# Moving code transfers, a split and two weight loads between the gate expansion and the expert loop

## The chip, the cores and the metric

One core of a Trainium2 chip. The metric is the device time of one execution in microseconds; the median of three runs stands for a kernel. The engines are named as in the profile: PE is TensorE, with PEld for its weight loads, DVE is VectorE, ACT is ScalarE, POOL is GpSimd, SP is SyncE, which here only issues transfers.

## The reference

The computation is two layers of a transformer over 128 context and 512 latent tokens of width 1024 (five tiles of 128 tokens). Each layer has a token mixer and then an expert layer (PEER) with 16384 experts, of which each token uses 16 in each of 8 heads:

```python
sv, si = lax.top_k(sc, PEER_TOPK)
cand = (sv[:, :, 0, :, None] + sv[:, :, 1, None, :]).reshape(t, PEER_HEADS, PEER_TOPK * PEER_TOPK)
...
top_v, top_p = lax.top_k(cand, PEER_TOPK)
experts = jnp.take_along_axis(cidx, top_p, axis=-1)
gates = jax.nn.softmax(top_v, axis=-1).astype(h.dtype)
...
act = jax.nn.gelu(jnp.einsum('cd,chkd->chk', xc, u_tab[ec]), approximate=False)
return jnp.einsum('chk,chkd->cd', gc * act, v_tab[ec])
```

## The kernel before

The expert layer is computed in two ways at once. For token tiles 0 and 1 the u and v rows of the chosen experts are gathered by POOL (`gather`, 512 indirect transfers per layer, each of one row per token) and multiplied on the DVE. For tiles 2 to 4 all experts are computed densely on TensorE: 64 blocks of 256 experts, an up product with u, gelu, a multiplication with a dense gate matrix, a down product with v. Each float32 matrix is split into a high and a low part and multiplied in three products, so each weight load (1 MB, 128 x 2048 floats, in a ring of four slots) is first split: the high part by ACT (`split_hi`, line 1723), the low part by the DVE (`split_lo`, line 2412, in place in the ring).

**The expansion.** The dense gate matrix comes from a code per token: the DVE selects the experts of a tile (`pick`) and writes 32 code rows (`coded`, line 2320), which SP stores to memory and reads back transposed in two halves (`code_turn`, line 680; the three buffers `codeT`, line 323, lie in ring slots 2, 1 and 3). TensorE then works through 32 quads of four tokens (`expand_tile`, line 1315): two compares of a quad's code with a match table into two PSUM banks, both made one-hot (`one_hot`, line 1729: both by ACT in the first two of these tiles; in the last of them one by the DVE, line 2495), then four small products and a copy by ACT into `stg` (`quad_out`). ACT stores each half tile (`store_half`), except for the last half, which SP stores in three pieces (`store_gates`). Tiles 2, 3 and 4 are called first, second and third tile here. The exponentials of a selection are taken by ACT between two quads of the tile before (`exp_best`, after quad 17), and the DVE waits for them in `chosen`. The first split of the loop's weights stands on ACT ahead of the third tile, with its low part on the DVE ahead of that tile's first one-hot; the second split on ACT stands between two quads, at n = 24 (line 1773).

**The loop.** It runs in turns of two blocks, 32 turns a layer, in four phases of eight turns (u rows of tile 0, v rows of tile 0, u and v rows of tile 1). PE's order is up 0, up 1, down 0, up 2, down 1, and so on. ACT takes the gelu of a block, a split, the high part of the gated block, a split. The DVE (`two_blocks`, line 2447) takes sixteen gathered rows per turn, and between them, for each block, the multiplication with the gates (`weigh`), two splits and the low part of the gated block.

**SP's queue** (lines 699 to 754) issues, in program order and behind waits of its own: the four first weight loads (`PEER` to `PEER + 3`, in the order 0, 2, 1, 3) with the code turns between, the gate stores, the gate loads `load_g` (384 KB for a block), the fifth weight load (`PEER + RING`), and in a loop the others with the gate loads between. Ahead of the fifth load stands a wait for the last gate store (`g_stored[1]`, line 727); `load_g` of the third block and later ones reads what that store wrote. POOL starts the first four gathers behind the stores of the first half tiles, and the others behind the stores `g_early` and `g_front` too (line 816).

Of the kernel before, what the change touches and what calls it, by code (L numbers as in the profile page):

```python
# [121 lines left out]
QUADS = P // 4  # L122
N_QUAD = ND * QUADS
CODE = 32
CODE_AT = (2, 1, 3)
BEST_AFTER = (17, 17)
N_SPLIT = 2 * NB
PARAM_DMAS = 4
# [51 lines left out]
def layer_at(l, per_layer, n):  # L180

    return l * per_layer + n


def trunk(nc, weights, u_rows, v_rows, consts, match_in, x_in, cond, bcol, rows, lnrows, cache_k, cache_v, x_wait,
          y, new_dk, new_dv, new_gk, new_gv, gate_matrix, gate_splits, code_rows):
    ctx = ExitStack()
    with ctx:
# [8 lines left out]
        def at(name, shape, offset, dt=F32):  # L197

            size = 1
            for s in shape:  # L200
                size *= s
            size = size // 2 if dt == BF16 else size
            assert offset + size <= slab_floats, (name, offset, size)
            t = nc.alloc_sbuf_tensor_at(name, [P] + list(shape), dt, offset=slab_at + 4 * offset)
            return t, offset + -(-size // 8) * 8
# [114 lines left out]
        assert t <= o  # L320
        cand_at = o
        code, _ = at("code", [CODE, P], cand_at, BF16)
        codeT = [at(f"codeT{n}", [P // 4, P], ring_at + CODE_AT[n] * SLOT, BF16)[0] for n in range(ND)]
        cand, o = at("cand", [8, 256], o)
        pairs, t = at("pairs", [HEADS, PAIRS], cand_at)
        whole, t = at("whole", [11, P], t, U32)
# [280 lines left out]
        def _(sp):  # L607
# [29 lines left out]
            with sp.Fori(0, LAYERS) as l:  # L637
# [52 lines left out]
                def expanded(t):  # L690

                    sp.wait_ge(match_full, layer_at(l, 2 * N_QUAD, 2 * QUADS * (t + 1)))

                def store_gates(b0, b1, done):

                    sp.dma_start(gate_matrix.rearrange("b p (g n) -> p b g n", g=2 * ND)[:, b0:b1, 2 * ND - 1, :],
                                 stg[:, 1, b0:b1, :, :].rearrange("p b j t -> p b (j t)")).then_inc(done, 16)

                sp.wait_ge(q_full, layer_at(l, N_Q, Q_DONE[3]))
                load(l, PEER)  # L700
                code_turn(0)
                code_turn(1)
                sp.wait_ge(sc_full, layer_at(l, NT, NT))
                expanded(0)
                load(l, PEER + 2)
                code_turn(2)
                expanded(1)
                load(l, PEER + 1)
                expanded(2)
                load(l, PEER + 3)  # L710
                sp.wait_ge(quad_ready, layer_at(l, N_QUAD, N_QUAD))
                store_gates(0, EARLY, g_early)
                store_gates(EARLY, NB // 2, g_front)
# [10 lines left out]
                load_g(1, 1)  # L724
                store_gates(NB // 2, NB, g_stored[1])
                sp.wait_ge(h_full, layer_at(l, 2 * NB, 2))
                sp.wait_ge(g_stored[1], layer_at(l, 16 * ND, 16 * ND))
                load(l, PEER + RING)
                with sp.Fori(0, NB // 2 - 2) as i:
                    for u in range(4):  # L730

                        b2 = u // 2
                        if u % 2 == 0:
                            sp.wait_ge(h_full, l * (2 * NB) + i * 4 + 2 * (b2 + 2))
                        else:
                            sp.wait_ge(v_full, l * NB + i * 2 + (b2 + 1))
                        sp.dma_start(ring[:, (RING + 1 + u) % RING, :],
                                     weights[bass.ds(l * PER_LAYER + i * 4 + (PEER + RING + 1 + u), 1)]
                                     .rearrange("o p f -> (o p) f")
                                     ).then_inc(slot_full[(RING + 1 + u) % RING], 16)  # L740
                        if u % 2 == 0:
                            sp.wait_ge(weighed, l * NB + i * 2 + (b2 + 1))
                            load_g(i * 2 + (2 + b2), b2)

# [653 lines left out]
        def _(act):  # L1398
# [18 lines left out]
            with act.Fori(0, LAYERS) as l:  # L1417
# [337 lines left out]
                                  stg[:, half, :, :, :].rearrange("p b j t -> p b (j t)")).then_inc(g_stored[half], 16)  # L1755

                for t in range(ND):
                    if t == ND - 1:
                        split_hi(0, 0)
                    for n in range(QUADS + 1):  # L1760
                        if n < QUADS:
                            if t < ND - 1:
                                one_hot(t, n, 0)
                            one_hot(t, n, 1)
                        if n:
                            quad_out(t, n - 1)
                        if n == 16 or n == 32 and t < ND - 1:
                            store_half(t, n // 16 - 1)
                        if t == 1 and n == 24:
                            act.wait_ge(sc_full, layer_at(l, NT, NT))  # L1770
                            nc.scalar.copy(hT_hi[:, :, :], hT[:, :, D0:T]).then_inc(hhi_ready, 1)
                        if t == 2 and n == 24:
                            split_hi(1, 0)
                        if t < ND - 1 and n == BEST_AFTER[t]:
                            exp_best(t + NS + 1, set_b)
# [50 lines left out]
        def _(dve):  # L1826
# [16 lines left out]
            with dve.Fori(0, LAYERS) as l:  # L1843
# [568 lines left out]
                def split_lo(s, n):  # L2412

                    dve.wait_ge(hi_ready, l * N_SPLIT + n + 1)
                    tt(ring_lo[:, s, :], ring[:, s, :], ring_hi[s][:, :].bitcast(F32), ALU.subtract).then_inc(split_ready, 1)  # L2415
# [68 lines left out]
                    for h in range(2):  # L2484
                        nc.vector.bn_stats(stats[:, t, h, :], x[:, t, 512 * h:512 * h + 512])

                split_lo(0, 0)
                dve.wait_ge(code_away, 16 * (l * ND + ND))
                for n in range(QUADS):


                    s = l * N_QUAD + (ND - 1) * QUADS + n
                    dve.wait_ge(match_full, 2 * s + 1)
                    dve.wait_ge(quad_full, s - 1)
                    ts_(hot_final[n % 2][:, 0, :, :].rearrange("p k n -> p (k n)"), bank(4), 0.0, None, ALU.max
                        ).then_inc(matched_a, 1)
# [181 lines left out]
```

## Time and profile before

| | |
|---|---|
| median of 3 runs | 4387.84 us (4379.69 to 4390.81) |
| profiled execution | 4387.16 us, span 4385.4 us |
| busy: PE, PEld | 4059.1 us (93%), 3577.9 us (82%) |
| busy: DVE, POOL, ACT | 3257.8 us (74%), 1990.5 us (45%), 1558.0 us (36%) |
| transfers | 1208.76 MB, mean 276 GB/s |

Shares over the whole span mix the token mixer, the expansion and the loop, so the rows below are taken by stretch. In the first layer the expansion begins at 905.91 us of the span and the loop's first gathered row follows some 160 us later; in the second layer the loop begins at about 3235 us. In a line of the timeline the first number is the start in microseconds from the start of the span, the second the duration, and the bracket at the end is how long the engine had been idle and what released it.

### The profile page before, as it was taken

Reading aid. Unit: us, or ns where it says so; the run is one execution under the profiler, and the core shown is the slowest. Engines: PE = TensorE matmul, PEld = TensorE weight load, DVE = VectorE, ACT = ScalarE, POOL = GpSimd, SP = SyncE. Lnnn points to the kernel's source line nnn. Section 1 sums busy time; section 2 is a strip of 40 time slices with the busy share of each in tenths; the row PEclk is TensorE's granted clock in tenths of the full one; section 3 lists DMA queues with packets and bytes.
Section 4 is the critical chain, followed back from the end, with each engine's and each line's share of the span. In section 5 each row is a group of like instructions: output and inputs, shape, how many; then the busy total and the mean of one; then the engine's idle time right before and its main releaser. Section 6 shows DMA issues by size and latency. Waiting matters only on the chain.

```text
span 4385.4 us, 66686 instructions
## 1 busy us (share of the span) xinstructions
PE 4059.1 (93%) x24156; PEld 3577.9 (82%) x24196; DVE 3257.8 (74%) x5675; ACT 1558.0 (36%) x2356; POOL 1990.5 (45%) x1105
## 2 busy tenths in 40 slices
PE   7999999888999999999889999997879999999996
PEld 6967889767998889988679677897669988899895
DVE  2436246885999999999952562478749999999998
ACT  3246222276333332333232552222853333233331
POOL 2210300001787778877522013000028877788784
PEclk9999999999999999999989999998989999999998
DMA  5411655448999999999834026453689999999996
GB/s 234 150 69 40 240 220 193 164 142 262 409 398 385 398 380 386 403 386 395 346 150 161 30 96 251 173 221 137 174 270 393 400 386 395 370 398 401 387 394 239
DMA packets 369413, 1208.76 MB, mean 276 GB/s; under 512 B 52288, under 2 KB 150640, under 8 KB 303152
## 3 DMA queue, kind: packets, MB, share of 16 engines
q1 hardware_dynamic: 130896, 580.43, 34.9%
q0 software_dynamic: 151328, 553.25, 32.6%
q10 hardware_dynamic: 86976, 72.35, 5.0%
q8 instruction: 120, 1.97, 0.2%
q14 instruction: 93, 0.76, 0.1%
HBM read 1089.79 MB, written 116.13 MB: 275 GB/s over the span
## 4 chain that ended last, share of the span: by engine, by line
PE 32%; DVE 25%; POOL 16%; DVEq 9%; issue 8%; DMA 5%; ACT 4%; another core or an unknown queue 1%; ACTq 0%; SPq 0%; POOLq 0%
POOL got_a L823 8%; PE PS L848 8%; POOL got_b L823 8%; DVE acc L2445 6%; PE PS L874 5%; PE PS L875 4%; PE PS L876 4%; DVE ring_lo L2415 4%; DVEq L2437 3%; DVE spare L2445 3%; DVEq L2422 3%; ACT hot L1737 2%; PE PS L852 2%; DMA ring<-weights 2%; PE PS L1033 2%
## 5 line engine op out<-in xcount | busy, mean ns | idle before, releaser
L1727 ACT CAST ring_hi<-ring 128x2048 fp32r<-128x2048 f32 x256 | 489.9, 1914 | 1305.7 <-DMA ring<-weights 1304.6
L874 PE MATMUL PS<-hT_hi,ring_hi 128*128 128x384 f32 x2048 | 687.0, 335 | 16.9 <-ACT act_g L1782 15.4
L876 PE MATMUL PS<-hT_hi,ring_lo 128*128 128x384 f32 x2048 | 686.9, 335 | 0.0
L875 PE MATMUL PS<-hT_lo,ring_hi 128*128 128x384 f32 x2048 | 686.3, 335 | 0.0
L874 PE MATMUL PS<-ring_hi,W_hi 128*128 128x512 f32 x1536 | 609.8, 397 | 58.5 <-DVE W_lo L2431 58.5
L875 PE MATMUL PS<-ring_lo,W_hi 128*128 128x512 f32 x1536 | 607.0, 395 | 0.0
L876 PE MATMUL PS<-ring_hi,W_lo 128*128 128x512 f32 x1536 | 607.0, 395 | 0.0
L2415 DVE TENSOR_TENSOR ring_lo<-ring,ring_hi 128x2048 fp32r<-128x2048 f32 x256 | 585.0, 2285 | 22.6 <-ACT ring_hi L1727 22.6
L823 POOL DMA_INDIRECT got_a<-u_rows,sidx x256 | 453.6, 1772 | 279.1 <-DMA gate_matrix<-stg 174.8
L823 POOL DMA_INDIRECT got_a<-v_rows,sidx x256 | 446.0, 1742 | 111.6 <-issue 54.6
L823 POOL DMA_INDIRECT got_b<-u_rows,sidx x256 | 432.8, 1691 | 121.6 <-issue 72.2
L823 POOL DMA_INDIRECT got_b<-v_rows,sidx x256 | 409.2, 1599 | 126.6 <-issue 63.4
L874 PEld LDWEIGHTS PS<-hT_hi,ring_hi 128*128 128x128 f32 x2048 | 385.5, 188 | 22.9 <-issue 18.1
L874 PEld LDWEIGHTS PS<-ring_hi,W_hi 128*128 128x128 f32 x1536 | 293.6, 191 | 126.9 <-DVE W_lo L2431 56.1
L875 PEld LDWEIGHTS PS<-hT_lo,ring_hi 128*128 128x128 f32 x2048 | 385.3, 188 | 4.8
L876 PEld LDWEIGHTS PS<-hT_hi,ring_lo 128*128 128x128 f32 x2048 | 385.4, 188 | 0.0
L794 POOL TENSOR_TENSOR ring_lo<-ring,mhi 128x2048 fp32r<-128x2048 f32 x24 | 114.8, 4782 | 556.3 <-ACT mhi L1551 556.3
L876 PEld LDWEIGHTS PS<-ring_hi,W_lo 128*128 128x128 f32 x1536 | 292.7, 191 | 62.4
L875 PEld LDWEIGHTS PS<-ring_lo,W_hi 128*128 128x128 f32 x1536 | 293.4, 191 | 58.9
L2442 DVE SCALAR_TENSOR_TENSOR got_a<-got_a,hT 128x1024 f32<-128x1024 f32 x256 | 305.6, 1222 | 34.6 <-issue 18.3
L2442 DVE SCALAR_TENSOR_TENSOR got_b<-got_b,hT 128x1024 f32<-128x1024 f32 x256 | 302.7, 1218 | 3.7 <-DMA got_b<-u_rows,sidx 3.7
L876 PE MATMUL PS<-in_hi,hT_lo 128*128 128x256 f32 x880 | 250.4, 285 | 0.0
(393 smaller groups left out, 8332.7 us busy)
## 6 DMA issues: line engine op xcount, KB each, us to landing
ring<-weights SPq DMA_DIRECT2D x410, 1024.0 KB, 7.8
G<-gate_matrix SPq DMA_DIRECT2D x128, 384.0 KB, 9.3
gate_matrix<-stg ACTq DMA_DIRECT2D x10, 4096.0 KB, 16.7
gate_splits<-mhi ACTq DMA_DIRECT2D x24, 1024.0 KB, 10.4
gate_splits<-ring_lo SPq DMA_DIRECT2D x24, 1024.0 KB, 10.1
ring_lo<-gate_splits SPq DMA_DIRECT2D x24, 1024.0 KB, 7.5
mhi<-gate_splits SPq DMA_DIRECT2D x24, 1024.0 KB, 4.8
code_rows<-code SPq DMA_DIRECT2D x6, 1024.0 KB, 7.7
```

The source lines that it names most:

```text
L794: nc.gpsimd.tensor_tensor(slot_lo_at(n), slot_at(n), mhi[g % 2][:, :].bitcast(F32), ALU.subtract).then_inc(mlo_ready, 1)
L823: pool.indirect_dma_start(out=got[n % GB], out_offset=None, in_=u_rows[:, :] if phase % 2 == 0 else v_rows[:, :], in_offset=bass.IndirectO ...
L848: last = mm(out, a, b, start=(n == 0), stop=(n == len(pairs) - 1))
L874: mm(out, a_hi, b_hi, start=first, stop=False)
L875: mm(out, a_hi, b_lo, start=False, stop=False)
L876: return mm(out, a_lo, b_hi, start=False, stop=final)
L1727: nc.scalar.copy(ring_hi[s][:, :], ring[:, s, :]).then_inc(hi_ready, 1)
L2415: tt(ring_lo[:, s, :], ring[:, s, :], ring_hi[s][:, :].bitcast(F32), ALU.subtract).then_inc(split_ready, 1)
L2422: dve.drain()
L2437: dve.drain()
L2442: stt(b3, b3, 1.0, hs, ALU.mult, ALU.mult, accum_out=pick16[:, c:c + 1]).then_inc(got_used, 1)
L2445: stt(sums[c % 4], b3, weight16[:, c:c + 1], sums[c % 4], ALU.mult, ALU.add).then_inc(got_used, 1)
```

## The change

Four moves, all in the stretch from the selection to the start of the loop:

- `code_turn(0)` goes ahead of the first weight load, behind a wait for the query product that frees ring slot 2 alone.
- The third tile's codes are read back into the room of the code table itself (`cand_at`), no longer into ring slot 3. The fourth weight load (`PEER + 3`) no longer waits for the end of the third tile and is issued behind `code_turn(2)`.
- The first split leaves the place ahead of the third tile: its ACT part stands behind the fifth step of that tile (n = 4), its DVE part ahead of the one-hot of n = 10.
- The wait for the last gate store moves from ahead of the fifth load to ahead of the third gate load, in the loop; the fifth and the sixth load stand ahead of it now.

```diff
-CODE_AT = (2, 1, 3)
+CODE_AT = (2, 1)
...
-        codeT = [at(f"codeT{n}", [P // 4, P], ring_at + CODE_AT[n] * SLOT, BF16)[0] for n in range(ND)]
+        codeT = [at(f"codeT{n}", [P // 4, P], ring_at + CODE_AT[n] * SLOT, BF16)[0] for n in range(NS)]
+        codeT.append(at("codeT_final", [P // 4, P], cand_at, BF16)[0])
...
+                sp.wait_ge(q_full, layer_at(l, N_Q, Q_DONE[1]))
+                code_turn(0)
                 sp.wait_ge(q_full, layer_at(l, N_Q, Q_DONE[3]))
                 load(l, PEER)
-                code_turn(0)
                 code_turn(1)
                 sp.wait_ge(sc_full, layer_at(l, NT, NT))
                 expanded(0)
                 load(l, PEER + 2)
                 code_turn(2)
+                load(l, PEER + 3)
                 expanded(1)
                 load(l, PEER + 1)
-                expanded(2)
-                load(l, PEER + 3)
                 sp.wait_ge(quad_ready, layer_at(l, N_QUAD, N_QUAD))
...
                 sp.wait_ge(h_full, layer_at(l, 2 * NB, 2))
-                sp.wait_ge(g_stored[1], layer_at(l, 16 * ND, 16 * ND))
                 load(l, PEER + RING)
...
                         if u % 2 == 0:
+                            if u == 0:
+                                sp.wait_ge(g_stored[1], layer_at(l, 16 * ND, 16 * ND))
                             sp.wait_ge(weighed, l * NB + i * 2 + (b2 + 1))
                             load_g(i * 2 + (2 + b2), b2)
...
                 for t in range(ND):
-                    if t == ND - 1:
-                        split_hi(0, 0)
                     for n in range(QUADS + 1):
...
+                        if t == ND - 1 and n == 4:
+                            split_hi(0, 0)
...
-                split_lo(0, 0)
                 dve.wait_ge(code_away, 16 * (l * ND + ND))
                 for n in range(QUADS):
+                    if n == 10:
+                        split_lo(0, 0)
```

## Rows read from the trace of the kernel before

**Rows 1.** part 4 of the page: chain that ended last, shares by engine

```profile
PE 32%; DVE 25%; POOL 16%; DVEq 9%; issue 8%; DMA 5%; ACT 4%; another core or an unknown queue 1%; ACTq 0%; SPq 0%; POOLq 0%
```

**Rows 2.** busy time by stretch: PE, PEld, DVE, ACT, POOL; clock, DMA share, GB/s

```profile
3235.00:3280.00 45.00, 28.67 (x134) 25.90 (x135) 18.67 (x26) 9.68 (x10) 18.67 (x14) 0.83 1.03 361
...
3280.00:3506.00 226.00, 226.00 (x1148) 206.88 (x1148) 213.06 (x280) 73.46 (x68) 188.89 (x106) 1.00 1.00 392
```

**Rows 3.** timeline of SP's queue (start, duration, transfer): code stores, both layers

```profile
892.63 0.33 SPq L684 DMA_DIRECT2D code_rows<-code  x1
...
3061.48 0.33 SPq L684 DMA_DIRECT2D code_rows<-code  x1
```

**Rows 4.** the code store's line (six issues, L684): landing times

```profile
DMA to landing us min/median/max: 7.2/7.7/8.5
```

**Rows 5.** timeline of the DVE: end of the first codes; wait for exponentials

```profile
888.17 1.09 DVE L2342 TENSOR_TENSOR code<-bits,code 128x896 bf16<-128x896 uint32 x1
...
936.10 0.29 DVE L2289 TENSOR_REDUCE pm<-pw 128x8 f32<-128x128 f32 x1 [7.40 <-ACT pw L1649]
...
3058.56 1.09 DVE L2342 TENSOR_TENSOR code<-bits,code 128x896 bf16<-128x896 uint32 x1
```

**Rows 6.** timeline of PE, first layer: first compares of first and second tile

```profile
905.91 0.63 PE L1300 MATMUL PS<-match,codeT 128*128 128x512 bf16 x1 [13.94 <-DMA codeT<-code_rows]
...
959.75 0.39 PE L1300 MATMUL PS<-match,codeT 128*128 128x512 bf16 x1 [1.80 <-ACT hot L1737]
```

**Rows 7.** timeline of all engines: hand-over to the third tile, first layer

```profile
1011.57 1.90 ACT L1727 CAST ring_hi<-ring 128x2048 fp32r<-128x2048 f32 x1 [0.53 <-ACT stg L1747]
...
1013.50 2.29 DVE L2415 TENSOR_TENSOR ring_lo<-ring,ring_hi 128x2048 fp32r<-128x2048 f32 x1 [10.74 <-ACT ring_hi L1727]
...
1015.71 0.68 DVE L2495 TENSOR_SCALAR hot_final<-PS 128x512 f32<-128x512 f32 x1
...
1016.45 1.03 PE L1300 MATMUL PS<-match,codeT 128*128 128x512 bf16 x2 [5.60 <-DVE hot_final L2495]
...
1023.01 0.59 PE L1300 MATMUL PS<-match,codeT 128*128 128x512 bf16 x2
```

**Rows 8.** timeline of the DVE: quads 23 to 25 of the third tile

```profile
1050.38 0.69 DVE L2495 TENSOR_SCALAR hot_final<-PS 128x512 f32<-128x512 f32 x1 [0.63 <-PE PS L1300]
...
1051.71 0.69 DVE L2495 TENSOR_SCALAR hot_final<-PS 128x512 f32<-128x512 f32 x1 [0.63 <-PE PS L1300]
...
1054.64 0.69 DVE L2495 TENSOR_SCALAR hot_final<-PS 128x512 f32<-128x512 f32 x1 [2.24 <-PE PS L1300]
```

**Rows 9.** timeline of SP and ACT: fifth and sixth load, second layer

```profile
3268.02 0.34 SPq L609 DMA_DIRECT2D ring<-weights  x1
...
3276.86 1.90 ACT L1727 CAST ring_hi<-ring 128x2048 fp32r<-128x2048 f32 x1 [25.23 <-DMA ring<-weights]
...
3280.63 1.90 ACT L1727 CAST ring_hi<-ring 128x2048 fp32r<-128x2048 f32 x1 [1.10 <-DMA ring<-weights]
```

**Rows 10.** timeline of PE: first down and third up product, both layers

```profile
1084.02 0.80 PE L874 MATMUL PS<-ring_hi,W_hi 128*128 128x512 f32 x1 [4.33 <-DVE W_lo L2431]
...
1097.40 0.48 PE L874 MATMUL PS<-hT_hi,ring_hi 128*128 128x384 f32 x1 [3.35 <-ACT act_g L1782]
...
3256.17 0.79 PE L874 MATMUL PS<-ring_hi,W_hi 128*128 128x512 f32 x1 [3.92 <-DVE W_lo L2431]
...
3279.29 0.66 PE L874 MATMUL PS<-hT_hi,ring_hi 128*128 128x384 f32 x1 [12.09 <-ACT act_g L1782]
```

**Rows 11.** timeline of the DVE: twelfth row and end of gathering, both layers

```profile
1101.77 1.22 DVE L2442 SCALAR_TENSOR_TENSOR got_a<-got_a,hT 128x1024 f32<-128x1024 f32 x1 [1.44 <-DMA got_a<-u_rows,sidx]
...
2165.61 1.23 DVE L2475 TENSOR_TENSOR acc<-acc 128x1024 f32<-128x1024 f32 x1 [0.32 <-issue]
...
3281.58 1.22 DVE L2442 SCALAR_TENSOR_TENSOR got_a<-got_a,hT 128x1024 f32<-128x1024 f32 x1
...
4344.92 1.23 DVE L2475 TENSOR_TENSOR acc<-acc 128x1024 f32<-128x1024 f32 x1 [0.32 <-issue]
```

## What the change should do to the time

> **What bounds the kernel now.** I read the chain of the page first. The reader sees that no engine owns it [rows 1]: it changes engine from stage to stage, so an edit has to be priced in its own stage. Next come the stretches [rows 2]. In the first 226 us of the second layer's main loop the TensorE is busy in all of them; the DVE has 12.9 us of slack there and the DMA engines are full. The 45 us before that are different: the TensorE works 28.67 of them at a granted clock of 0.83, and the DMA share is 1.03. So the loop is bound by TensorE with little to spare elsewhere, and its start is bound by transfers. The expansion ahead of it runs at the pace of the ScalarE's copies, once codes are there. The four edits touch only those two stretches, the expansion and the start of the loop, once per layer. The profiled run took 4387.16 us against a median of 4387.84 (span 4385.4); I work from 4387.16 and correct nothing for 0.7.
>
> **Codes of the first tile ahead of the weight load.** TensorE's first compare waits 13.94 us for the codes in the first layer [rows 6]. The DVE ends the codes at 888.17 + 1.09 = 889.26, but SP issues their store only at 892.63; in the second layer 3059.65 and 3061.48 [rows 3, 5]. In between SP waits for the last query product and issues the 1 MB load. Moved ahead, the store starts 3.3 and 1.8 us earlier. The store itself lands in 7.2 to 8.5 us [rows 4]; the slow ones are those right behind the weight load, so I take off another 1.2 and 1.1. That gives 4.5 + 2.9 = 7.4 us. The step moves one store and two loads past one weight load, and that load now starts some 6 us later (7.2 of landing and the two issues, less the 3.3). Its consumer is the first split at 1011.57 [rows 7], over 100 us on, so this costs nothing; without that cover it would cost the 6 us. SP now waits for the codes ahead of that load, with nothing else queued behind that is near due.
>
> Does the gain survive to the second tile? Its codes need the DVE, which could be last there. But the DVE sits idle 7.40 us in that tile's selection, until the ScalarE reaches the exponential at quad 17 of the first tile [rows 5]. An earlier first tile moves that exponential, and so the DVE and the second codes, by the same amount. I keep the 7.4. Bounds: 0 (the second codes come last) and 8.
>
> **Third codes in the code table's room.** This frees ring slot 3, so the fourth weight load (1 MB) leaves before the third tile rather than at its end. Its megabyte then moves while the third tile is expanded, when SP has only the second load to issue. At the loop's start the DMA engines are full: 1.049 MB at 361 GB/s [rows 2] is 2.9 us out of a queue that holds the gate stores, the gate loads and, by them, the gathers. The first down product waits 4.33 us and 3.92 us for what comes through that queue [rows 10], so 2.9 us fit. The trace has no run without that megabyte; bounds 0 and the 3.77 us that one load takes behind another [rows 9].
>
> **First split between quads.** At the hand-over to the third tile the ScalarE's split (1011.57), the DVE's (1013.50, 2.21 us to the next start) and the DVE's first copy (1015.71) stand in a row, and TensorE is idle 5.60 us [rows 7]. Taken away, what remains is a hand-over like the one to the second tile, 1.80 us [rows 6]: 3.8 us back. The first compares after the long idle also run longer, 1.03 us against 0.59, and the fifth starts 6.56 us after the first, where four periods of 1.32 [rows 8] are 5.28. After 1.80 us of idle the compares of the second tile show no such slow start (0.39 for one), so another 1.28 comes back. What is paid: the other ScalarE split already stands between quads, and there one period is 2.93 instead of 1.32, 1.61 us [rows 8]. The DVE's split has no twin; it takes 2.21 us of an engine that idles 0.63 per quad, so 1.58. Net 3.8 + 1.28 - 3.19 = 1.9 per layer, 3.8 in all. Bounds per layer: 0.6 (the slow start stays) and 5.1 (both splits vanish in slack).
>
> **Fifth load ahead of the gate wait.** In the second layer SP holds the fifth load until the last gate store has landed, 3268.02; it is in use at 3276.86, 8.84 us on [rows 9]. The ScalarE stands in line for it with the gelu of the second block behind, and TensorE idles 12.09 us for that gelu [rows 10]. Now the load is issued as soon as the first up product has freed its slot, but behind the 2 MB store in the same queue. Rows 9 show what being next in SP's queue is worth: the sixth load, issued right behind the fifth, is usable 3.77 us after it. So the fifth comes 3.77 instead of 8.84 us after the store: 5.1 us, and with the store itself 2.9 earlier, 8.0. The ends are 2.9 (the order changes nothing) and 12.09 + 2.9 = 15.0 (not held by the store at all). The Trainium skill, "DMA: Bandwidth & Descriptors", section "Queues, rings and completion order", says that each DMA engine consumes a ring's descriptors in ring order and that SP owns one ring per engine; by that the load cannot overtake the store, which is the case I take. The 3.77 us between the fifth and the sixth load agree.
>
> In the first layer TensorE loses only 3.35 us at the same place [rows 10], and the DVE is late too: its twelfth row waits 1.44 us for a gather [rows 11]. Pulling two loads (the sixth moves along, since the wait now stands behind it) into a full DMA gives the gathers less. The store being 2.9 us earlier helps them; up to 5.1 us of load traffic at their side takes half of its time back or all of it. I take 1.5 us; bounds 2.9 - 5.1 = -2.2 and 2.9 + 3.35 = 6.3. The moved wait itself is passed every second block, long satisfied, on an SP that has nothing late behind it; only the third gate load stands there, as it did.
>
> **Does the loop keep it?** The two layers are an experiment of their own. The twelfth row starts at 1101.77 and 3281.58, the end of the gathering (first sum of the last mix) at 2165.61 and 4344.92 [rows 11]: 1063.84 and 1063.34 us apart, although from the first down to the third up product they took 13.38 and 23.12 us [rows 10]. A shift ahead of that row passes through.
>
> **Sum.** 7.4 + 3.8 + 8.0 + 1.5 = 20.7 us: 4387.16 - 20.7 = 4366.5, call it 4367.
>
> **Rivals.**
> (a) The start returns nothing: what the pulled loads gain is taken from the gathers in both layers, and only 7.4 + 3.8 = 11.2 stays, 4376. For it: DMA share 1.03 [rows 2] and the first layer's gather waits. Against: in the second layer the DVE's twelfth row waited for no gather. The Trainium skill, "Trainium Kernel Development and Optimization", section "Key Constraints", says that transfers issued from SP, ScalarE and GpSimd share the same 16 DMA engines and interleave; by that this rival holds wherever a transfer is last, and the share of 1.03 agrees.
> (b) The fifth load is not held back by the store: 7 us more in the second layer, 4360. For it: nothing in the trace; against it, the 3.77 us spacing.
> (c) The code edit does not do what it says: the second tile's codes become the last wait and the 7.4 us come back there, 4374. Against: the DVE's 7.40 us of idle.
> (d) Slower: the gathers never catch up. If each of the 32 turns that gather u rows (two phases of eight turns in each of two layers) lost the 1.44 us that one row lost [rows 11], the loop would grow by 46 us: 4413. It decides from the point where a turn's rows come later than the DVE's slack, 12.9 us in 226. Against: the two layers' equal 1063 us.
> (e) All edits lie under other waits: 4387.
>
> **How the numbers follow.** Forecast 0.50; (a) 0.17, (b) 0.15, (c) 0.12, (d) 0.04, (e) 0.02. A change of 0.3% (13.2 us, to 4374.7) is about what a measurement of this kernel can tell from none. Faster by more: nearly all of the forecast (0.475) and of (b) (0.15), half of (c) and a third of (a), together 0.75. Slower: (d), 0.04. The rest, 0.21, is within 0.3%. The range reaches from 4355, the forecast with the better ends of the first layer's start (4.8 more) and of the splits (6.4 more), to 4379, which takes in (a) and (c) with some loss; it leaves out (d), (e) and the tails of the others.
>
> **What would show it.** Codes: first compare about 4.5 and 2.9 us earlier against the last query product, and the DVE's idle before the exponential's consumer shorter by as much. Split: no 5.60 us idle at the third tile, but two stretched periods, near quads 5 and 10. Fourth load: the first gate store lands sooner and the first down product waits under 2 us. Fifth load: TensorE's 12.09 us shrink to about 7, and the fifth split follows the store by about 4 us. I am wrong if the first tile's gain is gone at the second tile, if the twelfth row starts later than before against the first up product, or if the loop after it is longer than 1064 us.

## The result, and the profile after

The changed kernel takes 4355.47 us (median of 4 runs, 4349.21 to 4356.58) against 4383.76 us (4 runs, 4379.53 to 4390.81) before, a ratio of 0.9929 (95% interval 0.9915 to 0.9943): 28 us less by the medians, 31 by the ratio. The forecast was a gain of 20.7 us. So the direction was right and the gain a third to a half larger than forecast. The profiled run of after took 4349.21 us (span 4347.4), the fastest of its four; profile against profile the difference is 38.0 us, of which 7 to 10 belong to the two runs and not to the change.

The stretches that answer [rows 2], the start of the second layer's loop and what follows it (after the length: busy time of PE, PEld, DVE, ACT and POOL, granted clock, DMA share, GB/s):

```profile
3206.00:3251.00 45.00, 36.29 (x185) 34.05 (x186) 28.39 (x37) 14.83 (x14) 26.72 (x18) 0.92 1.04 378
3251.00:3477.00 226.00, 226.00 (x1147) 205.94 (x1146) 211.94 (x282) 71.92 (x67) 191.05 (x109) 1.00 1.01 399
```

TensorE works 36.29 of the first 45 us where it worked 28.67; the stretch after it is as before, and the DMA engines are full in both (shares 1.04 and 1.01). The change edits nothing in the loop but the place of the gate wait.

SP's queue and the first compares, the answers to [rows 3, 5, 6], timeline of after, first layer, then second:

```profile
888.60 0.33 SPq L685 DMA_DIRECT2D code_rows<-code  x1
893.43 1.75 SPq L689 DMA_DIRECT2D codeT<-code_rows  x2
895.44 2.00 SPq L610 DMA_DIRECT2D ring<-weights  x1
...
898.29 0.63 PE L1302 MATMUL PS<-match,codeT 128*128 128x512 bf16 x1 [7.25 <-DMA codeT<-code_rows]
...
928.43 0.29 DVE L2291 TENSOR_REDUCE pm<-pw 128x8 f32<-128x128 f32 x1 [0.41 <-ACT pw L1651]
...
3042.22 0.33 SPq L685 DMA_DIRECT2D code_rows<-code  x1
3047.05 1.86 SPq L689 DMA_DIRECT2D codeT<-code_rows  x2
...
3051.88 0.63 PE L1302 MATMUL PS<-match,codeT 128*128 128x512 bf16 x1 [7.02 <-DMA codeT<-code_rows]
```

The store leaves as the codes end and the read back is issued 4.83 us later in both layers, so the store had landed by then; in [rows 4] none landed in less than 7.2. TensorE waits 7.25 instead of 13.94 us. The DVE's idle ahead of the exponential's consumer, 7.40 us in [rows 5], is down to 0.41: the cover that lets the second tile follow the first is used up almost to the end.

The hand-over to the third tile, first layer, timeline of TensorE, the answer to [rows 7, 8]:

```profile
1003.70 0.39 PE L1302 MATMUL PS<-match,codeT_final 128*128 128x512 bf16 x1 [0.66 <-DVE hot_final L2498]
1004.47 0.39 PE L1302 MATMUL PS<-match,codeT_final 128*128 128x512 bf16 x1 [0.38 <-ACT hot_final L1739]
...
1012.70 0.39 PE L1302 MATMUL PS<-match,codeT_final 128*128 128x512 bf16 x1 [1.44 <-ACT hot_final L1739]
...
1020.42 0.61 PE L1302 MATMUL PS<-match,codeT_final 128*128 128x512 bf16 x2 [1.16 <-DVE hot_final L2498]
```

The 5.60 us are gone; the two splits show as two waits inside the tile, 1.44 and 1.16 us, near quads 5 and 10.

The start of the loop, the answer to [rows 9 to 11]. First SP, TensorE and ScalarE in the second layer, then the DVE's twelfth row and the end of the gathering in both layers:

```profile
3213.95 0.48 SPq L697 DMA_DIRECT2D gate_matrix<-stg  x1
3214.78 13.69 SPq L610 DMA_DIRECT2D ring<-weights  x1
3228.90 0.34 SPq L737 DMA_DIRECT2D ring<-weights  x1
3234.35 0.33 SPq L718 DMA_DIRECT2D G<-gate_matrix  x1
...
3224.36 0.50 PE L876 MATMUL PS<-ring_hi,W_hi 128*128 128x512 f32 x1 [1.43 <-DVE W_lo L2433]
3240.09 0.66 PE L876 MATMUL PS<-hT_hi,ring_hi 128*128 128x384 f32 x1 [7.27 <-ACT act_g L1784]
...
3237.65 1.90 ACT L1729 CAST ring_hi<-ring 128x2048 fp32r<-128x2048 f32 x1 [17.85 <-DMA ring<-weights]
...
1088.41 1.23 DVE L2444 SCALAR_TENSOR_TENSOR got_a<-got_a,hT 128x1024 f32<-128x1024 f32 x1 [0.72 <-DMA got_a<-u_rows,sidx]
2149.81 1.23 DVE L2477 TENSOR_TENSOR acc<-acc 128x1024 f32<-128x1024 f32 x1 [0.32 <-issue]
...
3242.38 1.22 DVE L2444 SCALAR_TENSOR_TENSOR got_a<-got_a,hT 128x1024 f32<-128x1024 f32 x1
4306.97 1.23 DVE L2477 TENSOR_TENSOR acc<-acc 128x1024 f32<-128x1024 f32 x1 [0.32 <-issue]
```

The third gate load is issued once the last gate store has landed (3234.35), and the fifth load is in use 3.3 us after that, not 8.84. TensorE's 12.09 us are 7.27, the 3.92 are 1.43. From the twelfth row to the end of the gathering it takes 1061.40 and 1064.59 us.

Stage by stage, each a difference of two rows (us, first and second layer; the third tile is counted from its first compares, 1010.26 and 3181.16 before and 1002.45 and 3156.20 after, to the first up product, 1062.78, 3235.33, 1052.27 and 3206.01):

| stage | before | after | gain, both layers | forecast |
|---|---|---|---|---|
| codes' end to first compare | 16.65, 15.22 | 9.71, 9.69 | 12.5 | 7.4 |
| first compare to third tile | 104.35, 106.29 | 104.16, 104.32 | 2.2 | 0 |
| third tile | 52.52, 54.17 | 49.82, 49.81 | 7.1 | 3.8 |
| first up product to twelfth row | 38.99, 46.25 | 36.14, 36.37 | 12.7 | 9.5 |
| twelfth row to end of gathering | 1063.84, 1063.34 | 1061.40, 1064.59 | 1.2 | 0 |
| all else | | | 2.3 | 0 |

All three edited stages gave more than forecast. Two profiles can't say how much of that is the change. The experiments apply one edit at a time, and each of them is a further profile of the stages that it leaves alone.

### The profile page after: what moved, and what is told of

Same layout as the page of the kernel before. It is cut to its first block, busy times and chain, and to the rows that moved or that the text cites. A ratio compares the mean times of both kernels' runs of the same rounds, so it can differ in the third digit from the quotient of the medians.

```text
span 4347.4 us, 66684 instructions
## 1 busy us (share of the span) xinstructions
PE 4046.8 (93%) x24156; PEld 3563.9 (82%) x24196; DVE 3258.3 (75%) x5675; ACT 1558.2 (36%) x2356; POOL 1998.4 (46%) x1105
## 3 DMA queue, kind: packets, MB, share of 16 engines
q0 software_dynamic: 151328, 553.25, 32.7%
## 4 chain that ended last, share of the span: by engine, by line
PE 32%; DVE 26%; POOL 15%; DVEq 9%; issue 8%; ACT 5%; DMA 4%; ACTq 0%; another core or an unknown queue 0%; SPq 0%; POOLq 0%
PE PS L850 8%; POOL got_a L825 8%; POOL got_b L825 7%; DVE acc L2447 6%; PE PS L876 5%; DVE ring_lo L2417 5%; PE PS L877 5%; PE PS L878 5%; DVEq L2439 3%; DVE spare L2447 3%; DVEq L2424 3%; ACT hot L1739 3%; DMA ring<-weights 3%; PE PS L854 2%; PE PS L1035 2%
```

## The experiments

**The codes alone.**

```diff
+                sp.wait_ge(q_full, layer_at(l, N_Q, Q_DONE[1]))
+                code_turn(0)
                 sp.wait_ge(q_full, layer_at(l, N_Q, Q_DONE[3]))
                 load(l, PEER)
-                code_turn(0)
                 code_turn(1)
```

> Of the change only the first tile's code turn ahead of the weight load. Theory 1 (the gain is that of the mechanism named, but a store with no weight load ahead of it lands sooner than the 7.2 us that the forecast took): the codes' end to TensorE's first compare falls from 16.65 and 15.22 us to 9.7 us in both layers, since the store then lands 4.8 us after its issue as in the changed kernel; nothing is given back later; 12.5 us in all, 4371. Theory 2 (the forecast's size, 4.5 + 2.9): 12.2 us from the codes to the first compare, 4376. Theory 3 (the second tile's codes come last): the first compare is early, the first up product is not; 4384.

Measured: 4369.95 us against 4382.01, ratio 0.9959 (0.9943 to 0.9974). Codes' end to first compare: 9.31 and 9.35 us instead of 16.65 and 15.22; first compare to third tile 104.57 and 104.70, where the kernel before has 104.35 and 106.29. Theory 1: the gain comes whole in both layers and none of it goes at the second tile.

**The fourth load alone** (third codes in the code table's room, `load(l, PEER + 3)` behind `code_turn(2)`).

> Of the change only the third codes in the code table's room, with the fourth weight load ahead of the third tile. Theory 1 (its megabyte leaves the queue ahead of the gate stores): the gate stores at the tile's end land some 4 us sooner (4.5 instead of 8.8 us to the gate load's issue), the first up product to the twelfth row is 2.9 us shorter in both layers (36.1 and 43.3 us instead of 38.99 and 46.25), 5.8 us in all, 4378. Theory 2 (the start of the second layer is set by the fifth load, which stays behind the gate wait): the first layer gains 2.9, the second nothing, 4381. Theory 3 (the early load runs into the third tile's codes or the gate stores of ScalarE): the third tile's first compare later by up to 3.8 us a layer, 4384 or more.

Measured: 4384.41 us, 0.9993 (0.9982 to 1.0004): nothing. First up product to twelfth row 44.74 and 45.90 us. Timeline of SP and, last, ScalarE, first layer:

```profile
1071.51 0.45 SPq L697 DMA_DIRECT2D gate_matrix<-stg  x1
1094.74 0.34 SPq L610 DMA_DIRECT2D ring<-weights  x1
...
1103.62 1.90 ACT L1727 CAST ring_hi<-ring 128x2048 fp32r<-128x2048 f32 x1 [26.55 <-DMA ring<-weights]
```

What moved in that stretch (columns as in the result's first rows):

```profile
1071.51:1094.74 23.23, 17.44 (x88) 15.36 (x87) 15.57 (x20) 3.12 (x3) 16.61 (x12) 0.97 1.04 358
```

The gate store leaves 7.9 us after the first up product (11.1 and 10.4 in the kernel before) but needs 23.2 us to land. The gathers are let go 2 to 3 us earlier too, and POOL starts 12 of them in that stretch: at 358 GB/s 8.3 MB moved, of which the store is 2. That the gathers are what holds it up is read from this one stretch and not tested by a run of its own. The fifth load still stands behind that landing. The first gate load did come sooner (its multiplication 11.64 us after the first up product against 14.87), and the time went into the wait for the fifth load. Theory 2 was nearest, but not even the first layer gained.

**The split alone** (ScalarE's part at n = 4, the DVE's at n = 10).

> Of the change only the first split between the quads of the third tile. Theory 1 (the hand-over cost more than was forecast because TensorE runs its compares slowly for two to three quads after the 5.6 us of idle in the second layer): the last first-compare of the second tile to the first up product falls from 52.52 and 54.17 us to 49.8 in both layers, 7.1 us in all, and to 9 if the second tile of the second layer, 2.0 us longer before, gains too; 4375 to 4377. Theory 2 (the forecast): 1.9 a layer, 50.6 and 52.3 us, 4380. Theory 3 (the extra came with the earlier codes and not with the split): the second layer keeps its slow quads, 1.9 in the first layer, none in the second, 4382.

Measured: 4377.65 us, 0.9983 (0.9972 to 0.9995), and 49.82 and 49.83 us for the third tile, as theory 1 has it (the row that the expectation starts from is the third tile's own first compare). What makes the hand-over dear is seen in its first quads, from the third tile's first compares to those of its sixth quad: kernel before in both layers, with a row each for the matmuls right behind the idle, then after (columns as above; the clock is third from the end):

```profile
1010.26:1023.01 12.75, 7.10 (x43) 5.76 (x42) 5.66 (x6) 6.83 (x10) 0.00 (x0) 0.87 1.05 319
3181.16:3195.56 14.40, 8.75 (x44) 6.92 (x42) 5.66 (x6) 7.03 (x10) 0.00 (x0) 0.76 1.05 317
...
1016.45:1018.99 2.54, 2.54 (x10) 2.12 (x11) 0.69 (x1) 0.60 (x1) 0.00 (x0) 0.50 1.06 298
...
3187.40:3192.40 5.00, 5.00 (x20) 4.19 (x21) 1.38 (x2) 1.78 (x3) 0.00 (x0) 0.50 1.05 295
```

```profile
1002.45:1009.56 7.11, 6.02 (x44) 4.80 (x42) 3.46 (x5) 5.04 (x9) 0.00 (x0) 1.00 1.02 314
3156.20:3163.31 7.11, 6.01 (x44) 4.80 (x42) 3.46 (x5) 5.04 (x9) 0.00 (x0) 1.00 1.01 354
```

After 5.60 us of idle TensorE runs at the lower of its two levels (a granted clock of 0.50, 1.2 instead of 2.4 GHz) for a part of the stretch, and that part differs: the same matmuls take 7.10 or 8.75 us, and 6.02 without the idle. The profiles of the five kernels that keep the old split show ten third tiles, four of 52.5 to 52.6 us and six of 54.0 to 54.2; the nine profiles with the new one show 49.81 to 49.85 eighteen times.

**The fifth load alone** (the gate wait moved behind the sixth load).

> Of the change only the gate wait moved behind the fifth and the sixth load. Theory 1 (the load leaves behind the store in the same queue): in the second layer the fifth split follows the store by 3 to 4 us instead of 8.84, up product one to the twelfth row 5 to 7 us shorter (39 to 41 instead of 46.25), in the first layer no gain (38.99 within 1.5), 4378. Theory 2 (the pulled loads take the time from the gathers and from the gate loads): the second layer gains 2 to 3, the first loses 2, 4383. Theory 3 (not held back by the store): 12 us in the second layer, 4372.

Measured: 4381.74 us, 0.9994 (0.9984 to 1.0003). First up product to twelfth row 40.62 and 39.52 us. The fifth split comes 30.39 and 33.00 us after the first up product, but now the gathers are late. Timeline of the DVE, first layer:

```profile
1090.41 1.23 DVE L2443 SCALAR_TENSOR_TENSOR got_b<-got_b,hT 128x1024 f32<-128x1024 f32 x1 [1.43 <-DMA got_b<-u_rows,sidx]
1093.49 1.23 DVE L2443 SCALAR_TENSOR_TENSOR got_b<-got_b,hT 128x1024 f32<-128x1024 f32 x1 [1.84 <-DMA got_b<-u_rows,sidx]
1095.63 1.23 DVE L2443 SCALAR_TENSOR_TENSOR got_a<-got_a,hT 128x1024 f32<-128x1024 f32 x1 [0.90 <-DMA got_a<-u_rows,sidx]
1098.65 1.23 DVE L2443 SCALAR_TENSOR_TENSOR got_a<-got_a,hT 128x1024 f32<-128x1024 f32 x1 [1.79 <-DMA got_a<-u_rows,sidx]
1100.15 0.99 DVE L2426 TENSOR_TENSOR wtmp<-act_g,G 128x768 f32<-128x768 f32 x1 [0.27 <-issue]
```

The multiplication with the second block's gates (last line) waits for nothing of TensorE or ScalarE: four rows in a row ahead of it waited for their gathers. The second layer's stage came as theory 1 has it, but in the time nothing can be told.

**Fourth and fifth load together.**

> Of the change only the fourth load ahead of the third tile and the gate wait behind the fifth and sixth load, the two edits that meet at the start of the loop; each alone moved the time from the first up product to the twelfth row little (44.74 and 45.90 us, 40.62 and 39.52 us, against 38.99 and 46.25 before). Theory 1 (the twelfth row is the later of two paths, that of the fifth load and that of the gathers; each edit shortens one): both together give 36 to 37 us in both layers as in the changed kernel, 12 us less than before in all, 4370. Theory 2 (the parts add, as in the forecast): by the two runs alone about 42 to 43, no gain, 4382; by the forecast's own terms 36.1 to 37.5 in the first and 38.3 in the second layer, 9.5 us less, 4372.5, and then the two layers differ. Theory 3 (the changed kernel's short start comes from the earlier codes or the moved split): 40 us or more.

Measured: 4375.75 us, 0.9978 (0.9967 to 0.9988), with 36.15 and 37.71 us from the first up product to the twelfth row. DVE and ScalarE, first layer:

```profile
1094.75 1.90 ACT L1728 CAST ring_hi<-ring 128x2048 fp32r<-128x2048 f32 x1 [17.42 <-DMA ring<-weights]
...
1097.45 0.96 DVE L2426 TENSOR_TENSOR wtmp<-act_g,G 128x768 f32<-128x768 f32 x1 [6.56 <-ACT act_g L1783]
```

The fifth split comes 31.43 us after the first up product, no sooner than with the fifth load alone, but the DVE has its rows and waits for the gelu. So the stage ends with the later of two paths: the fifth load's, which the gate wait held, and the gathers', which wait for the gate stores that the fourth load held up. Each edit shortens one path; only both shorten the stage. For the second path POOL shows it: the first gather that waits for these stores starts 13.3 us after the first up product with the fifth load alone, in both layers, and 9.9 and 10.4 us after it with both.

The run's number doesn't tell theory 1 from the forecast's own terms in theory 2: 36.15 and 37.71 us and 9 us of time fit those as well. What speaks against adding is the two runs with one edit each. Their stages, 45.32 and 40.07 us on average, add up to no gain on the 42.51 us of the kernels that have neither edit, and both together take 36.93. By the times alone it isn't clear: the two ratios with one edit multiply to 0.9987, which still lies within the interval of the run with both.

**A load between the code store and its read back** (changed kernel; `load(l, PEER)` with its wait goes inside `code_turn(0)`, behind the store).

> The changed kernel with the first weight load issued between the first code store and the two transfers that read it back (SP still waits there for the store to land). Theory 1 (a load costs what stands behind it in SP's queue): the store lands in 4.8 us as in the changed kernel, the read back lands later by the load, so the codes' end to the first compare grows from 9.7 us by 2 to 4 us a layer; 4360. Theory 2 (a load in flight slows the store too, whichever was issued first, since both share the DMA engines): the store lands in 7 to 8.5 us, 13 us from the codes to the first compare, 4362. Theory 3 (by the time of the read back the load is through): no change, 4355.

Measured: 4358.21 us, 0.9934 (0.9917 to 0.9951); codes' end to first compare 10.81 and 10.86 us. SP and TensorE, first layer:

```profile
888.98 0.33 SPq L685 DMA_DIRECT2D code_rows<-code  x1
891.76 0.33 SPq L610 DMA_DIRECT2D ring<-weights  x1
893.83 2.91 SPq L691 DMA_DIRECT2D codeT<-code_rows  x2
...
899.76 0.63 PE L1302 MATMUL PS<-match,codeT 128*128 128x512 bf16 x1 [8.19 <-DMA codeT<-code_rows]
```

The store lands in 4.85 us although the megabyte is issued 2.8 us behind it; what is issued behind the load, the read back, takes 1.1 us longer to the compare (5.93 against 4.86). That is theory 1, though under the 2 to 4 us that it gave: here the store paid nothing for the load behind it and the read back 1.1 us for the load ahead of it. Whether the read back pays for its place in the queue or for sharing the DMA engines with a load still under way, this run can't tell. In the time the 2 us can't be told.

**The fifth load ahead of the last gate store** (changed kernel, `store_gates(NB // 2, NB, g_stored[1])` moved behind `load(l, PEER + RING)`).

> The changed kernel with the fifth load issued ahead of the 2 MB store of the last half tile instead of behind it. Theory 1 (the load is held back by the store ahead of it in its queue): the fifth split, 30.6 and 31.6 us after the first up product, comes at 20 to 24 us, TensorE's wait before the third up product (7.27 us in the second layer) goes; the twelfth row is then the gathers', 34 to 36 us instead of 36.1 and 36.4; the third gate load and its multiplication come later by no more than the time of one load; 1 to 2 us a layer, 4352. Theory 2 (store, load and gathers share the engines and the place in the queue means little): the fifth split stays at 29 to 31 us, no change, 4355. Theory 3 (the store now comes last): the third block's gates are late, TensorE waits there up to 4 us a layer, 4360.

Measured: 4357.69 us, 0.9934 (0.9918 to 0.9951). ScalarE's splits of the fifth and the sixth load and TensorE's second down product, first layer:

```profile
1068.46 1.90 ACT L1729 CAST ring_hi<-ring 128x2048 fp32r<-128x2048 f32 x1 [3.78 <-DMA ring<-weights]
1092.37 1.90 ACT L1729 CAST ring_hi<-ring 128x2048 fp32r<-128x2048 f32 x1 [21.24 <-DMA ring<-weights]
...
1096.05 0.79 PE L876 MATMUL PS<-ring_hi,W_hi 128*128 128x512 f32 x1 [10.01 <-DVE W_lo L2433]
```

The fifth split comes 16.6 us after the first up product instead of 31, the twelfth row 30.4 and 30.3 us after it, and all of it is given back: the store now stands ahead of the sixth load, whose split comes 40.5 us after the first up product instead of 34.4. ScalarE and the DVE stand in line for it, and TensorE's wait has moved from the third up product (6.43 us in the first layer of the changed kernel) to the second down product (10.01). From the twelfth row to the end of the gathering it takes 1072.0 and 1073.8 us, so start and loop together take 1102.5 and 1104.1 us against 1097.5 and 1101.0 in the changed kernel. Theory 1 is right on the queue; theory 3 is nearest on the time, though what is late is the sixth load and not the gates.

**The sixth load back behind the gate wait** (changed kernel), twice, and beside it **the changed kernel again**.

> The changed kernel with the sixth load back behind the gate wait; only the fifth stays ahead of it. Theory 1 (what counts is the fifth): the twelfth row stays at 36 us from the first up product, the sixth split is ready some us later but is not last; 4355. Theory 2 (the sixth's megabyte is taken from the gathers): the first layer's gather waits (0.93, 2.55 and 0.72 us) shrink, 1 to 2 us faster there, 4353. Theory 3 (the sixth is needed as early as the fifth): the split behind it, 34.4 us after the first up product, moves to 36 or later and the twelfth row with it, 2 to 3 us a layer, 4360.

> The changed kernel with the sixth load behind the gate wait again, in more rounds and beside the changed kernel. Theory 1 (the stages of its first profile showed no gain: 37.6 and 35.1 us at the start, the same sum as the changed kernel's, and equal loops): same time as the changed kernel within 2 us, 4354. Theory 2 (its first median, 5.9 us below the changed kernel's, is real): 4349 against 4355, and a loop shorter by 2 us a layer.

> The changed kernel once more, beside the three others of this call, for a second profile. Theory 1 (the stages carry the gain, the rest is scatter): the codes to the first compare 9.7 us and the third tile 49.8 us to within 0.2 in both layers, the start 36 to 38 us, the loop 1061 to 1065 us, and the time 4355. Theory 2 (part of the first profile's 38 us belongs to the change and lies outside these stages): 4349, with a loop of 1061.4 us in the first layer again.

Measured: 4349.56 us (ratio 0.9918, 0.9902 to 0.9935) in four executions; 4354.29 us (0.9935, 0.9921 to 0.9949) in six more, beside 4354.69 us (0.9932, 0.9919 to 0.9945) for the changed kernel. The six undo the four: the sixth load's place is worth nothing that can be told. The changed kernel's second profile (span 4353.4) has 9.29 and 9.28 us from the codes to the first compare, 49.85 and 49.82 for the third tile, 36.60 and 39.48 for the start, 1062.76 and 1063.75 for the loop. The third tile and the loop came as expected; the codes are 0.4 us shorter, and the second layer's start lies above the 36 to 38 us that were expected. The stages repeat, the start least well.

**ScalarE's first turn reordered**, alone and with the sixth load held.

```diff
                 weight_hi(0, 0)
+                gelu(1)
                 split_hi(0, 1)
-                block_of(0, 1)
+                weight_hi(1, 1)
+                split_hi(1, 1)
+                split_hi(2, 1)
```

> The changed kernel with ScalarE's first turn reordered: the gelu of the second block ahead of the split of the fifth load, and the high part of that block's gated values ahead of the split of the sixth. Theory 1 (TensorE's wait at the third up product is the ScalarE standing in line for the load, and nothing else is late): the third up product follows the first down product without the 7.27 us, the multiplication with the gates of the second block comes at 28 to 31 us instead of 33.3 and 34.4, and 2 us in the first and 5 in the second layer are kept; 4349. Theory 2 (the gathers and the fifth load are just as late): the third up product is early, the twelfth row stays at 36 us, the first down product after it waits instead; 4355.

> The reordered first turn of ScalarE together with the sixth load back behind the gate wait. Theory 1 (with the sixth held, the fifth is split at 28 to 30 us instead of 30.6 and 31.6, and the reorder no longer hides it): 2 to 4 us faster than either alone, 4347. Theory 2 (the sixth is then what is late, since the third up product moved up by 7 us): as the reorder alone or 2 us slower.

Measured: 4350.44 us, 0.9923 (0.9910 to 0.9936), and 4351.56 us, 0.9924 (0.9912 to 0.9936), against 0.9932 (0.9919 to 0.9945) for the changed kernel measured beside them. TensorE's wait at the third up product is gone and the next one has moved to the second down product, 3.33 us in the first layer with the reorder alone. The medians are 4 and 3 us lower and the intervals overlap. Start and loop together take 1101.84 and 1098.66 us with the reorder alone, 1096.09 and 1101.26 with both, 1099.36 and 1103.23 in the second profile of the changed kernel: 2 and 5 us less over two layers, where one stage scatters by as much. Against its first profile, 1097.54 and 1100.96, they are 2 us more and 1 us less. The reorder may be the better version; these runs don't settle it.

## Why the prediction was right in sign and too small

Fourteen profiles allow means by stage. Without its edit and with it (both layers of every kernel that has the stage in that form): codes to first compare 16.21 (10 values) and 9.42 us (16); third tile 53.48 (10) and 49.82 (18); first up product to twelfth row 42.51 (6) and 37.16 (8, both edits, sixth load ahead); twelfth row to end of gathering 1064.0 (6) and 1063.4 (8). Per layer that is 6.8, 3.65 and 5.35 us; for two layers 13.6 + 7.3 + 10.7 = 31.6 us, and the ratio says 31. So the three edited stages account for the gain. Of the 10.9 us that the forecast lacks, 6.2 lie in the codes, 3.5 in the split and 1.2 at the start of the loop.

**Codes of the first tile: the mis-sized term.** Forecast 4.5 + 2.9, measured 6.8 a layer. The earlier issue was right (3.3 and 1.8 us; it is now 0.03 behind the codes). The landing was not. I took 7.2 us as the landing of a store with no load ahead, from the fastest of six. But only two of the six stand behind a weight load; the other four go out while ScalarE stores gates. What moved from a store's issue to its landing shows it, first the changed kernel's first store in both layers, then the second and third store of the kernel before, first layer (columns as above):

```profile
888.60:893.43 4.83, 2.44 (x22) 2.25 (x21) 4.63 (x29) 0.37 (x1) 0.00 (x0) 1.00 0.54 219
3042.22:3047.05 4.83, 2.63 (x24) 2.44 (x22) 4.63 (x29) 0.37 (x1) 0.00 (x0) 1.00 0.54 219
```

```profile
945.03:953.07 8.04, 7.85 (x57) 6.10 (x56) 7.83 (x53) 8.04 (x17) 0.00 (x0) 1.00 0.72 240
995.38:1002.64 7.26, 4.42 (x33) 3.61 (x33) 3.24 (x1) 7.26 (x11) 0.00 (x0) 1.00 0.94 312
```

The first two move 219 GB/s x 4.83 us = 1.06 MB, the store and nothing else; the others 1.93 and 2.27 MB in the same sense, so about half of it was foreign. The trace of before had no undisturbed store, and 7.2 was a bound and not the value. With 4.83 us in its place the forecast's own sum gives 12.4 us for two layers, where the two profiles differ by 12.5. The Trainium skill, "DMA: Bandwidth & Descriptors", section "Anatomy of one DMA — SWDGE (gpsimd) path", fits a GpSimd transfer by 2.0 us plus its bytes at 436 GB/s, an estimate of 4.4 us for 1.05 MB; this store is SP's, and its 4.83 us lie near it. Left out was also that the two layers' 16.65 and 15.22 us are two draws: ten values lie between 15.22 and 16.92. The step that asked whether the gain survives to the second tile held, with 0.41 us of the cover left.

**First split between quads: right mechanism, one layer read.** The working gave 5.08 back and 3.19 paid; the first layer shows 5.64 and 2.94 (7.11 instead of 12.75 us for the first quads; the DVE's split costs 1.32 and not 1.58). So 2.7 against 1.9 in that layer. The larger miss is that I took the slow start from the first layer alone. The second layer's rows, in the same trace, were 1.65 us longer, and the longer form is the commoner one.

**Third codes and fifth load: the sum nearly right, its reason wrong.** Forecast 1.5 + 8.0, measured 10.7 in all, but the same in both layers; that the sum came near is luck. The forecast had one megabyte worth 2.9 us and a place in the queue worth 5.1, added up, with a discount in the first layer. The two runs with one edit each gave nothing that the timing can tell, the run with both gave it. By the stages' means the parts don't add; they are two paths of which the later counts. The layers' difference (3.35 against 12.09 us of TensorE's idle) was no property of the layers. The issue of the fifth load, timeline of SP, in the kernel before (first layer; the second is in [rows 9]) and in the run with the codes alone (both layers):

```profile
1087.05 0.34 SPq L609 DMA_DIRECT2D ring<-weights  x1
```

```profile
1086.80 0.34 SPq L609 DMA_DIRECT2D ring<-weights  x1
...
3251.93 0.34 SPq L609 DMA_DIRECT2D ring<-weights  x1
```

That is 24.3 and 32.7 us after the first up product in the one and 29.2 and 28.6 in the other, from the same instructions at that place. What moved from the last gate store's issue to the issue of the load that waits for it, kernel before, first and second layer (columns as above):

```profile
1073.90:1087.05 13.15, 8.82 (x41) 7.92 (x40) 7.33 (x8) 0.84 (x1) 8.16 (x6) 0.88 1.06 337
3245.71:3268.02 22.31, 17.58 (x74) 14.77 (x72) 15.57 (x20) 1.39 (x2) 16.63 (x12) 0.85 1.04 372
```

At 337 and 372 GB/s these are 4.4 and 8.3 MB. The DMA engines are full in both stretches, and POOL starts 6 gathers in the one and 12 in the other, so the store lands late where more gathered rows move beside it. A longer stretch also takes in more gathers, so this says where the time goes; why the first layer's gathers took so little of it was not found.

**The order in the queue** was forecast right: the load did not pass the store, and its split came 3.3 us after the store's landing. With the store behind it the split comes at 16.6 instead of 31 us. The Trainium skill, "DMA: Bandwidth & Descriptors", section "Queues, rings and completion order", has descriptors consumed in ring order on each engine; the two places agree with it. The price of that order was seen only in part: whatever is put ahead is paid for by what is then behind.

**The loop keeps it**: 1063.4 against 1064.0 us. That step held for this change, but the twelfth row is not a safe mark in general: with the load ahead of the store 6 us at that row were lost behind it.

**The rivals.** (a), that the start gives nothing, fell: it gave 5.35 us a layer. But the fifth load alone does show gathers that come last; that run can't tell whether the load slows them or the late gate stores do. (b), that the store doesn't hold the load back, fell: issued ahead of the store, the load was split 14 us sooner. (c) fell: with the codes alone the third tile begins 104.57 and 104.70 us after the first compare (104.35 and 106.29 before), so the 7.4 us did not come back there. (d) fell: the loop isn't longer. (e) fell.

## What to carry to other kernels

- Where a loop runs over two layers, the trace holds each stage twice. Put a difference between the layers down to scatter until the same stage in another profile says otherwise, and read a term from both.
- A stage fed by several transfers ends with the last of them: two edits that each free one path may be worth nothing alone and all of it together, so price them as a pair.
- The fastest row of a line is not its undisturbed price; look at what else each of those rows had beside it.

## What was not expected of the hardware

- The last gate store (2 MB), issued beside the gathers, landed 13.2 to 22.3 us after its issue in six starts of the loop with the same instructions around it (the kernel before, the codes alone, the split alone), and 23.2 and 23.7 us after it where it was issued 3 us sooner (the fourth load alone), each counted to the issue of the fifth load, which waits for it. The Trainium skill, "Trainium Kernel Development and Optimization", section "Key Constraints", says that transfers from SP, ScalarE and GpSimd interleave on the same 16 engines; the 23.2 us agree with that.
- The same 5.60 us of TensorE idle are followed by a granted clock of 0.87 or 0.76 over the next quads, as if by lot, while two waits of 0.66 and 0.38 us left it at 1.00.
- The store of the codes (1.05 MB) lands in 4.8 us when nothing else moves and in 8.4 us right behind one weight load of the same size.
